# The seam between the first feed-forward network and the mixers: strip transfers moved to the load queue, GpSimd's work behind the last add of squares, low halves first on VectorE

### What is the reference?

```python
h = concat(meta, x)                                   # 528 tokens x 1024 features
h = h + 0.5 * swiglu(rmsnorm(h), w_gate, w_up, w_down)   # first FFN, D_FF = 2816
u = rmsnorm(h) ; z = u @ w_in                         # columns for both mixers
y_a = gla_mixer(...)      # chunked gated linear attention, 4 heads
y_b = dsa_mixer(...)      # indexer scores, top-k keys, 8 heads, bias table rel_bias
h = h + (sigmoid(ga) * (y_a @ w_up_a) + sigmoid(gb) * (y_b @ w_up_b)) @ w_out
h = h + 0.5 * swiglu(rmsnorm(h), ...)                 # second FFN
return rmsnorm(h)[:, 16:]
```

### What was edited?

The four strip DMAs leave ScalarE and are issued by SP after the last weight tile of the stream and ahead of `wk1`. GpSimd makes the low half of G_MISC + 2 only after all squares are added, and copies `hown` behind it. VectorE makes the last low half `xl` ahead of the last two adds of squares. PE does the first step of G_MISC + 1 ahead of `norm_sum`.

```diff
@@ SyncE, after the last stream(g)
+            sp.wait_ge(s["line_st"], 16)
+            sp.wait_ge(s["act_lo"], FT)
+            for t in range(TILES):
+                sp.dma_start(strip[:, t, :], bass.AP(bias_line, t * (AH // TILES) * LINE + OWN - 1,
+                                                     [[LINE, AH // TILES], [-1, OWN], [1, NT]])).then_inc(s["strip_in"], 16)
@@ GpSimd
             for g in range(SPLIT, G_END):
+                if g == G_MISC + 2:
+                    pool.wait_ge(s["ss_acc"], 2 * KT - 1)
                 lo(g)
-                if g == G_MISC + 1:
+                if g == G_MISC + 2:
                     pool.wait_ge(s["evac"], G_MISC)
                     pool.tensor_copy(hown[:, :, :], hT[:, :, OWN0:NT]).then_inc(s["hown_ok"], 1)
@@ ScalarE
-            act.wait_ge(s["act_lo"], FT)
-            act.wait_ge(s["line_st"], 16)
-            for t in range(TILES):
-                act.dma_start(strip[:, t, :], bass.AP(bias_line, t * (AH // TILES) * LINE + OWN - 1,
-                                                      [[LINE, AH // TILES], [-1, OWN], [1, NT]])).then_inc(s["strip_in"], 16)
             act.activation(rms2[:, :], eps[:, :], ACT.Sqrt)
@@ TensorE
             chunk_mm(G_MISC, KT, xh, xl, (s["x_lo"], KT))
+            chunk_mm(G_MISC + 1, KT, xh, xl, None, range(0, 1))
             norm_sum()
-            chunk_mm(G_MISC + 1, KT, xh, xl)
+            chunk_mm(G_MISC + 1, KT, xh, xl, None, range(1, KT))
@@ VectorE
                     if last and m:
                         x_low(m - 1, V_MIX, 1)
-                        add_square(m - 1)
+                        if m < KT - 1:
+                            add_square(m - 1)
             x_low(KT - 1, V_MIX, 1)
+            add_square(KT - 2)
             add_square(KT - 1)
```

### What did one profiled run look like?

One profiled execution on the slowest core, in us unless ns is written; L12 is line 12 of the kernel. 1 busy time (PEld: TensorE's weight loads), 2 busy tenths in 40 slices (PEclk: granted clock), 3 DMA queues, 4 the chain that ended last, 5 costly groups with the idle time before them and its releaser, 6 DMA issues. The chain is left out here.

```text
span 707.5 us, 11489 instructions; the slowest of 8 cores (698.7 to 707.5 us)
## 1 busy us (share of the span) xinstructions
PE 681.8 (96%) x5079; PEld 583.6 (82%) x5079; DVE 272.2 (38%) x346; ACT 209.6 (30%) x328; POOL 190.8 (27%) x134
## 2 busy tenths in 40 slices
PE   8999999999999999999999989989999999999875
PEld 8999999999999999999999987726667768753343
DVE  3553543463246324632463955592532000011101
ACT  4632322222222222222222722128624321111010
POOL 0144524542544254426442631100260000000000
PEclk9999999999999999999999999999999999999998
DMA  8346636623732144214311423367963799799991
GB/s 233 101 130 170 215 94 184 211 92 115 216 120 65 48 130 124 61 46 138 121 55 46 140 77 144 119 245 251 321 261 109 290 330 331 279 303 322 329 361 52
DMA packets 24505, 123.44 MB, mean 174 GB/s; under 512 B 2864, under 2 KB 5680, under 8 KB 19976
## 3 DMA queue, kind: packets, MB, share of 16 engines
q1 hardware_dynamic: 23488, 121.21, 52.8%
q10 hardware_dynamic: 968, 1.51, 0.6%
HBM read 122.42 MB, written 0.28 MB: 173 GB/s over the span
## 5 line engine op out<-in xcount | busy, mean ns | idle before, releaser
L415 POOL TENSOR_TENSOR wl<-raw,wh 128x1024 fp32r<-128x1024 f32 (+2 forms) x94 | 170.9, 1822 | 263.1 <-ACT wh L468 237.8
L753 PE MATMUL pb<-xh,wh 128*128 128x264 f32 x784 | 161.5, 287 | 5.2 <-DVE xl L1221 4.0
L753 PE MATMUL pb<-xl,wh 128*128 128x264 f32 x784 | 160.7, 286 | 0.0
L753 PE MATMUL pb<-xh,wl 128*128 128x264 f32 x784 | 160.4, 286 | 0.0
L468 ACT ACTIVATE wh<-raw 128x1024 fp32r<-128x1024 f32 (+2 forms) x97 | 80.6, 831 | 258.6 <-PE pb L753 235.6
L753 PEld LDWEIGHTS pb<-xh,wh 128*128 128x128 f32 x784 | 122.5, 189 | 7.2 <-issue 3.1
L753 PEld LDWEIGHTS pb<-xl,wh 128*128 128x128 f32 x784 | 122.2, 189 | 0.0
L753 PEld LDWEIGHTS pb<-xh,wl 128*128 128x128 f32 x784 | 122.2, 190 | 0.0
L753 PE MATMUL pb<-ah,wh 128*128 128x264 f32 x352 | 71.8, 285 | 0.0
L753 PE MATMUL pb<-ah,wl 128*128 128x264 f32 x352 | 71.6, 285 | 0.0
L753 PE MATMUL pb<-al,wh 128*128 128x264 f32 x352 | 71.6, 285 | 0.0
(11 more groups left out here) (265 smaller groups left out, 614.2 us busy)
## 6 DMA issues: line engine op xcount, KB each, us to landing
ring<-in_w_own SPq DMA_DIRECT2D x19, 2048.0 KB, 11.8
raw<-in_w_up SPq DMA_DIRECT2D x44, 512.0 KB, 3.8
ring<-in_w_own SPq DMA_DIRECT2D x20, 512.0 KB, 5.0
raw<-in_w_down SPq DMA_DIRECT2D x32, 256.0 KB, 2.7
late_gla<-in_w_own SPq DMA_DIRECT2D x3, 2048.0 KB, 15.6
late_bias<-in_w_own SPq DMA_DIRECT2D x3, 2048.0 KB, 21.4
late_rows<-in_w_own SPq DMA_DIRECT2D x3, 2048.0 KB, 18.5
ring<-in_w_own SPq DMA_DIRECT2D x4, 1536.0 KB, 23.5
```

The costliest lines, as they stand in the source:

```text
L415: pool.tensor_tensor(wl[:, g % SPLIT, 0:cols], raw[:, g % RAW, 0:cols], f(wh[:, g % SPLIT, 0:cols]), ALU.subtract).then_inc(s["w_lo"], 1)
L753: mm = pe.matmul(pb[:, b + i, 0:HALF], w, x[:, k, i * HALF:(i + 1) * HALF], start=k == 0 and n == 0, stop=k == kts - 1 and n == 2)
```

### How fast was the old version?

| | us |
|---|---|
| median of three runs | 708.58 (708.46 to 709.35) |
| the profiled execution | 709.27 |
| its span on the slowest core, core 6 | 707.5 |
| spans of all cores | 698.7 to 707.5 |
| PE busy | 681.8 (96%) |
| DVE, ACT, POOL busy | 272.2, 209.6, 190.8 |
| q1 (the load queue of SP) | 121.21 MB |
| q10 (the queue of ACT) | 1.51 MB |

### What happened to the run time?

New time over old: 0.9939, so faster.

| | before | after |
|---|---|---|
| median, six runs each | 708.97 us (708.09 to 710.04) | 704.08 us (702.80 to 705.76) |
| ratio | | 0.9939, 95% interval 0.9924 to 0.9955 |
| span of the slowest core of the profiled execution | 707.5 us (core 6) | 701.0 us (core 5) |

The kernel became 4.3 us faster by the ratio, with 3.2 to 5.4 us inside the interval, and 4.9 us by the medians. The forecast was a gain of 3.86 us and a time of 704.7 us; the median is 704.08 us. The slowest core differs from one execution to the next, so the seams are compared by the distances inside one core.

The account below looks back on a forecast made before the run. PE, busy 96% of the span, was taken as the bound, with three seam holes on core 6: 2.26 + 1.20 + 0.40 = 3.86 us off the 708.58 us median gives 704.7 us; range 703.3 to 706.9.

Parts of the forecast that it names:

- The three holes: PE's gaps on core 6 before misc's last step, gate_z(0) and gate_z(1): 2.26, 1.20 and 0.40 us, all predicted to close.
- GpSimd in the chain behind the root: GpSimd's moved low halves and copy delay VectorE behind the reciprocal by 0.4 us, inside 3.5 us to spare before gate_z(0).
- VectorE and PE reordered: Last low half before the last two adds, norm sum one step later: PE does not wait; no separate gain was given.
- The shift down to the end: The 3.86 us gain lasts past the gr1 wait to the final loads, since PE's own progress releases them.
- absorbed the gain: Rival, 8%: the loads at the end are limited by shared bandwidth, so an earlier PE only waits longer: 708.6 us.
- The sum: Gain from closing PE's three waits around the seam: 2.26 + 1.20 + 0.40 = 3.86 us.
- the upper bound: Gain of about 4.1 us if the 0.1 us hidden in PE's restart after each hole comes back too.
- The clock falls: Core 0's 1.2 GHz stretch after the first hole was expected to vanish, core 0 gaining about as much as core 6.
- The slower rival: Rival, 6%: strips in the load queue delay wk1, gr0 and gr1, so PE waits; a 6 us delay gives 710.7 us.
- 29 us of margin: Argument against a loss: strips counted to end near 431, while a loss needs them to end past 460.

Follow-up runs that it names:

- the cover gone: The changed kernel, but SP issues the four strips only after the wait for iq, ahead of wk1; measured ratio 1.0074 to the kernel before the change.

### Why was the prediction right, and where it was off?

The three holes. Right: all closed on all cores, the first by GpSimd's part and the other two by the strips' move, as the experiments show. The last low half took about 0.8 us, the root came at once, `mz` was there at 420.13 and PE asked for it at 423.86, 3.7 us to spare where I had counted 3.5.

GpSimd in the chain behind the root. The reciprocal was not stretched, right. The hold of 0.4 us behind it did not come: GpSimd's low half ended at 414.30 + 2.39 = 416.69, the reciprocal at 416.76. The cause is a term of mine: the copy `hown` takes 0.61 us and not 1.08. Its 1.08 most likely held a block by VectorE's low half, which ran at the same time; the copy takes 1.08 or 1.09 us wherever it stands in that place, on every core of three kernels.

VectorE and PE reordered. I gave each a place in the story of the closed holes, without a price. Their part is nothing that shows: with GpSimd quiet the old order leaves no hole either.

The shift down to the end. Right: the wait for `gr1` stays at 1.7 to 2.5 us on the four slowest cores, and nothing at the end absorbed the gain. From `gate_z(1)` to the end core 6 took 274.3 us before and core 5 takes 273.1 us now, and the load that ends the chain lands in 33.6 to 35.8 us on the eight cores, where it took 37.15 us on core 6.

The sum. 3.86 us against 4.3 (3.2 to 5.4) by the ratio. The seam itself gave 4.05 us, close to the 4.1 that I had set as the upper bound: the restart behind each hole comes back too, and I had left it out of the forecast. The clock falls of five cores left with the hole, as I expected of them, and core 0 was right to count as gaining like core 6: by the same reckoning its seam went from 432.46 - 410.38 = 22.08 us to 17.88 us. What is left of the difference is smaller than the interval, so no cause is sought for it.

The slower rival. It did not happen where the strips stand. The strips moved until about 429.5 where I counted 431, and `wk1` landed in 10.4 us (8.3 on core 6 before), which nothing waited for. But two numbers in the argument were wrong. I wrote that with the cover gone `wk1` would be issued some 13 us later and land by 453, and that the strips had 29 us of margin. With the cover gone `wk1` landed at 439.6 + 26.1 = 465.7, and a delay of the strips by 22 us, with their end near 450 (issued from 428.5, moving for some 21 us), cost 1.35% (1.0074 against 0.9939), some 9.5 us. I had written that a loss needs an end past 460. The failed step, which the forecast did not rest on, was to price a load behind the strips by its own time when alone. The Trainium skill, page DMA: Bandwidth & Descriptors, section Queues, rings and completion order, has the rule that each DMA engine consumes the descriptors of a ring in their order. The trace agrees in kind: the strips move at a DMA share of 0.13 for some 20 us, and `gr1` behind them landed while only a share of 0.12 was at work. Why 2 MB loads need 20 to 27 us there, more than the rest of the strips' time and their own together, is not settled; an issue of 2.7 to 5.4 us is a part of it.

### What carries over to other kernels?

When a hole on the critical engine is closed, ask what the next wait hangs on: if that is a fixed time elsewhere (here the end of ScalarE's DMA issues), the hole only moves. Undo the parts one by one, since two that are worth -0.2% and nothing alone made -0.6% together, and two of the four parts were not needed. A slow transfer on few DMA engines belongs where the queue it uses has nothing else to issue for its whole length, and nothing wanted soon behind it.

### What did the runs show of the hardware?

A DMA issue is not free behind a slow transfer on the same queue: 0.33 us normally, 2.7 to 5.4 us for the 2 MB load right behind the strips, 15.19 us for the 128 KB `gnorm` (11.9 to 15.2 on the eight cores). VectorE and GpSimd held each other up: VectorE's add of squares took 2.90 us beside a low half of GpSimd and 0.69 us without, and GpSimd's copy took 1.08 us beside a low half of VectorE and 0.61 us beside the reciprocal. The reciprocal took its 3.45 us beside GpSimd, before and after. A hole of 2.1 us on PE was followed on five of eight cores, in the kernel before and with the strips alone, by a stretch at 1.2 GHz with PE busy; the wait of 1.48 us with GpSimd's part undone was followed by one on no core. The stretch costs 1.6 us where PE has nothing else to wait for, and next to nothing where it would have waited later in any case (a seam of 22.08 us on core 0 against 21.93 us on core 6, both before).
